# A two-layer decoder trunk on one core: the last expert pair added by one-hot matmuls, the embedding projection inside the expert loop

**Profiler page.** One profiled execution on the slowest core, in us unless ns is written; L12 is line 12 of the kernel. 1 busy time (PEld: TensorE's weight loads), 2 busy tenths in 40 slices (PEclk: granted clock), 3 DMA queues, 4 the chain that ended last, 5 costly groups with the idle time before them and its releaser, 6 DMA issues.

```text
span 1195.1 us, 14411 instructions
## 1 busy us (share of the span) xinstructions
PE 1090.0 (91%) x5746; PEld 587.0 (49%) x5746; DVE 357.4 (30%) x724; ACT 234.4 (20%) x546; POOL 118.4 (10%) x149
## 2 busy tenths in 40 slices
PE   7999999999899778779999999999989987877898
PEld 5434445547555444444444644344665544444443
DVE  2124135534531111112531314332363221111251
ACT  3230223222100000003442122332210000000330
POOL 9100110000111111101000000100021111110000
PEclk9999999999999999999999999999999999999999
DMA  9911101017799999996721231600779999999711
GB/s 287 331 72 70 71 1 71 1 53 283 296 413 420 422 421 420 420 384 247 281 78 70 98 117 40 170 1 18 256 273 390 420 421 421 421 421 419 284 62 44
DMA packets 66649, 280.49 MB, mean 235 GB/s; under 512 B 11256, under 2 KB 14568, under 8 KB 41000
## 3 DMA queue, kind: packets, MB, share of 16 engines
q1 hardware_dynamic: 52472, 252.00, 54.3%
q0 software_dynamic: 10304, 17.86, 4.2%
q10 hardware_dynamic: 3824, 9.96, 2.2%
HBM read 272.37 MB, written 24.18 MB: 248 GB/s over the span
## 4 chain that ended last, share of the span: by engine, by line
PE 66%; DMA 26%; DVE 4%; ACT 2%; SPq 1%; issue 1%; POOLq 0%; ACTq 0%; DVEq 0%
DMA ring<-in_moe_w_up_dram 23%; PE psum_banks L1561 10%; PE psum_banks L522 10%; PE psum_banks L1875 9%; PE psum_banks L453 8%; PE psum_banks L928 5%; PE psum_banks L1587 4%; PE psum_banks L920 3%; PE psum_banks L939 2%; PE psum_banks L532 2%; DMA ring<-in_ple_w_gate_dram 2%; PE psum_banks L632 2%; PE psum_banks L438 1%; PE psum_banks L578 1%; PE psum_banks L567 1%
## 5 line engine op out<-in xcount | busy, mean ns | idle before, releaser
L1561 PE MATMUL psum_banks<-ring,work 128*64 128x256 f32 x1952 | 231.3, 389 | 52.4 <-DMA ring<-in_moe_w_up_dram 35.3
L1561 PEld LDWEIGHTS psum_banks<-ring,work 128*64 128x64 f32 x1952 | 156.2, 140 | 133.8 <-issue 72.2
L1587 PE MATMUL psum_banks<-ring,work 128*64 128x512 f32 x512 | 116.9, 598 | 6.7 <-DMA ring<-in_moe_w_down_dram 3.6
L522 PE MATMUL psum_banks<-ring,aT 128*128 128x512 f32 x256 | 115.2, 607 | 3.8 <-DMA ring<-in_even_w_in_dram 3.8
L1875 PE MATMUL psum_banks<-ring,aT 128*128 128x512 f32 x256 | 113.0, 600 | 4.0 <-DMA ring<-in_ple_w_gate_dram 4.0
L453 PE MATMUL psum_banks<-ring,work 128*128 128x512 f32 x208 | 92.5, 603 | 0.8 <-ACT work L1130 0.8
L1604 DVE TENSOR_TENSOR work<-work,psum_banks 128x256 f32<-128x256 f32 x32 | 13.5, 421 | 241.4 <-ACT work L1623 241.3
L1523 POOL DMA_INDIRECT aT<-x_rows,x_row x32 | 32.9, 1027 | 493.8 <-DVE y_row L1498 274.2
L522 PEld LDWEIGHTS psum_banks<-ring,aT 128*128 128x128 f32 x256 | 49.0, 195 | 62.9 <-issue 62.9
L1875 PEld LDWEIGHTS psum_banks<-ring,aT 128*128 128x128 f32 x256 | 48.6, 192 | 62.9 <-issue 62.9
L1623 ACT ACTIVATE work<-psum_banks 128x256 f32<-128x256 f32 x32 | 12.3, 384 | 322.6 <-PE psum_banks L1561 322.6
(11 more groups left out here) (290 smaller groups left out, 1114.0 us busy)
## 6 DMA issues: line engine op xcount, KB each, us to landing
ring<-in_moe_w_down_dram SPq DMA_DIRECT2D x64, 1024.0 KB, 24.4
ring<-in_moe_w_up_dram SPq DMA_DIRECT2D x62, 1024.0 KB, 24.7
ring<-in_moe_w_gate_dram SPq DMA_DIRECT2D x60, 1024.0 KB, 25.4
ring<-in_even_w_in_dram SPq DMA_DIRECT2D x10, 1024.0 KB, 19.3
ring<-in_ple_w_gate_dram SPq DMA_DIRECT2D x8, 1024.0 KB, 18.0
ring<-in_odd_w_in_dram SPq DMA_DIRECT2D x7, 1024.0 KB, 11.8
ring<-in_even_w_out_dram SPq DMA_DIRECT2D x4, 1024.0 KB, 12.6
x_rows<-work ACTq DMA_DIRECT2D x8, 512.0 KB, 5.0
```

The lines of the kernel that those rows point to most:

```text
L522: last = pe.matmul(PS[:, bank, :], aT[:, c, P * t:P * (t + 1)], slot(n0 + c // 4, 4)[:, c % 4, :], start=(c == 0), stop=(c == KC - 1))
L1561: last = pe.matmul(PS[CAP * e:CAP * (e + 1), 4, FE * part:FE * (part + 1)], xT[:, q, c, CAP * e:CAP * (e + 1)], weights(l, it, q, 2 * part ...
L1587: last = pe.matmul(PS[CAP * e:CAP * (e + 1), 6 + n, :], hidT[:, q, f, CAP * e:CAP * (e + 1)], weights(l, it, q, 4 + e)[:, f, HALF * n:HALF ...
```

**Starting point.**

| what | value |
|---|---|
| median of 3 runs | 1198.2 us (1194.89 to 1202.43) |
| the profiled execution | 1196.86 us, span 1195.1 us |
| TensorE busy | 1090.0 us, 91% |
| VectorE, ScalarE, GpSimd busy | 357.4, 234.4, 118.4 us |
| moved by DMA | 280.49 MB, mean 235 GB/s |
| mean granted TensorE clock | 0.987 |

**Task.**

```python
def hierarchical_moe(x, ...):           # x: 512 tokens x 1024
    ...                                 # top-1 of 4 groups, top-2 of its 8 experts
    combine = jnp.einsum('tk,tke->te', p_e, jax.nn.one_hot(expert_id, N_EXPERTS, dtype=jnp.float32))
    h = jax.nn.silu(jnp.einsum('td,edf->tef', x, w_gate)) * jnp.einsum('td,edf->tef', x, w_up)
    h = h * combine.astype(h.dtype)[..., None]
    return jnp.einsum('tef,efd->td', h, w_down)      # 32 experts, f = 256

def reference(...):
    for i in range(DEPTH):              # 2 layers
        ...                             # mixers, h = h + mix
        m = rmsnorm(h, norm_ffn[i]).reshape(B * S, D)
        h = h + hierarchical_moe(m, ...).reshape(B, S, D)
        gate = jax.nn.sigmoid(rmsnorm(h, ple_norm[i]) @ ple_w_gate[i])
        h = h + gate * (p[i] @ ple_w_proj[i])        # p: 512 x 256
    return h
```

**Modification.**

- The rows of y_rows start as zeros, written once. Pair 15 (experts 30 and 31) is no longer stored there; `wpair` holds its one-hot places times the tokens' weights, is turned once in the loop, and a matmul with `ysb` gives each tile's part, which VectorE adds to h.
- The row loads of tiles 0 and 1 are asked for once pair 14's rows are stored and pair 15's hidden values are turned; tile 0's two rows are added inside pair 15's step.
- The projection's weights get the place that pair 2's third extra block leaves, loaded after that pair's up matmuls; its input `p` is loaded in pair 2's step, turned in pair 7's, and the eight parts of the projection are spread over pairs 8 to 14.
- A fourth extra block (pair 2's second up block) is loaded ahead of the loop, so 92 ring blocks are left for the experts, not 93. The loop now covers pairs 3 to 6, and pairs 7 to 15 are written out.
- Where the projection stood, TensorE does filler matmuls (`keep_busy_pe`), 10 and 5 of them.

The diff, cut to its core:

```diff
-        extra = (area(0, 8), area(8, 16), aflat[:, 2 * D:4 * D])
+        extra = (area(0, 8), area(8, 16), aflat[:, 2 * D:4 * D], area(52, 60))
...
-        gath = [area(k, k + 8).rearrange("p (k d) -> p k d", k=2) for k in (38, 46)]
-        late = (area(38, 42), area(42, 46))
+        gath = [v.rearrange("p (k d) -> p k d", k=2)[:, :, 0:D] for v in (area(46, 54), area(32, 44))]
...
+        wpair = area(30, 32).rearrange("p (t e s) -> p t e s", t=NT, e=2)
+        wpairT = area(54, 56)
+        pproj = aflat[:, 2 * D:4 * D].rearrange("p (k n) -> p k n", k=2)
+        y_zero = area(40, 44)
...
-        emb = area(20, 36).rearrange("p (m s) -> p m s", m=2 * NT)
+        emb = area(0, 16).rearrange("p (m s) -> p m s", m=2 * NT)
+        xn_tail = area(20, 36).rearrange("p (t d) -> p t d", t=NT)
...
+        def tail_dve(dve, chain, l):
+
+            u = 3 * l + 2
+            last_add_dve(dve, l, 0)
+            rows_add_dve(dve, l, 1, 0)
+            xn_dve(dve, chain, u, 0)
+            rows_add_dve(dve, l, 1, 1)
+            copy_aT_dve(dve, u, 0)
+            last_add_dve(dve, l, 1)
+            xn_dve(dve, chain, u, 1)
+            for t in (2, 3):
+                for k in range(2):
+                    rows_add_dve(dve, l, t, k)
+                if t == 2:
+                    copy_aT_dve(dve, u, 1)
+                last_add_dve(dve, l, t)
+                xn_dve(dve, chain, u, t)
+            copy_aT_dve(dve, u, 2)
+            copy_aT_dve(dve, u, 3)
 
         def out_norm_dve(dve, chain, l):
...
+            dve.wait_ge(y_zeroed, 16)
...
 
         def router_pe(pe, l):
-            embed_pe(pe, l)
-            keep_busy_pe(pe, 4, 10)
+            keep_busy_pe(pe, 4, 18)
...
+            chain.step(v.tensor_scalar(kept, rk, float((EXPERTS - 2) * CAP), None, ALU.is_lt))
...
+            chain.step(v.tensor_tensor(prob_rows[:, :, :], prob[:, :, :], kept, ALU.mult))
+            chain.link(v.tensor_reduce(prob_last[:, :, :], share, AX.X, ALU.add))
+            v.tensor_tensor(wpair, sel_b[len(CHUNKS) - 1][:, :, 2:4, :],
+                            prob_last[:, :, :].unsqueeze(3).to_broadcast([P, NT, 2, CAP]),
+                            ALU.mult).then_inc(pos_ready, 1)
...
-            for g in range(PAIRS):
+            for g in range(PAIRS - 1):
...
+            if proj:
+                embed_pe(pe, l)
+            for m in ms:
+                if m == 0:
+                    wpair_pe(pe, l)
+                project_pe(pe, l, m)
             pe.wait_ge(hid_ready, g + 1)
...
                 copy_xT(l, it + q, 1 - q, 1, dve)
+            else:
+                for k in range(2):
+                    rows_add_dve(dve, l, 0, k)
+            if 0 in ms:
+                dve.wait_ge(w_turned, l + 1)
+                nc.vector.tensor_copy(wpairT, PS[:, 1, :]).then_inc(w_copied, 1)
             dve.wait_ge(down_hi, g + 1)
             if not isinstance(it, int) or g >= 2:
 
...
             nc.scalar.activation(sgate[:, q, :], PS[:, 4, 0:FE], ACT.Silu).then_inc(silu_ready, 1)
+            if isinstance(it, int) and 2 * it + q == EXTRA_PAIR:
+                act.dma_start(psb[:, :, :], a["p"][l, 0].rearrange("(t q) d -> q t d", q=P)).then_inc(p_loaded, 16)
+            if proj:
+                act.wait_ge(p_turned, l + 1)
+                for k in range(2):
+                    nc.scalar.activation(pT[:, k, :], PS[:, k, :], ACT.Copy).then_inc(p_copied, 1)
+            for m in ms:
+                project_act(act, l, m)
+            if isinstance(it, int) and 2 * it + q == PAIRS - 1:
+                nc.scalar.activation(nmax[:, 0:1], eps[:, :], ACT.Sqrt)
             act.wait_ge(down_lo, g + 1)
             if not isinstance(it, int) or g >= 2:
...
+        STORES = (STEPS, STEPS - 1)
+        PROJ_PAIR = 7
+        PROJ = {8: (0,), 9: (1,), 10: (2,), 11: (3, 4), 12: (5,), 13: (6,), 14: (7,)}
...
         def y_load(eng, l, t):
 
-            if t < 2:
+            if t == 0:
                 for q in range(2):
-                    eng.wait_ge(y_stored[q], 16 * STEPS * (l + 1))
+                    eng.wait_ge(y_stored[q], 16 * STORES[q] * (l + 1))
+            elif t == 1:
+                eng.wait_ge(hid_turned, PAIRS * (l + 1))
             else:
-                eng.wait_ge(h_ready, NT * (3 * l + 1) + t - 1)
+                eng.wait_ge(*rows_added(l, t - 2, 1))
             eng.dma_start(gath[t % 2], y_rows.rearrange("(t p k) d -> t p k d", t=NT, k=2)[t]
...
+        def rows_added(l, t, k):
+
+            return row_used, 2 * NT * l + 2 * t + k + 1
+
+        def rows_add_dve(dve, l, t, k):
+            if k:
+                dve.wait_ge(*rows_added(l, t, 0))
+            else:
+                dve.wait_ge(rows_loaded_y[t % 2], 16 * (2 * l + t // 2 + 1))
+            nc.vector.scalar_tensor_tensor(out=h[:, t, :], in0=gath[t % 2][:, k, :], scalar=prob_rows[:, t, k:k + 1],
+                                           in1=h[:, t, :], op0=ALU.mult, op1=ALU.add).then_inc(row_used, 1)
+
+        def last_rows_pe(pe, l, t):
+
+            if t == 0:
+                pe.wait_ge(w_copied, l + 1)
+            for n in range(2):
+                if t == 0:
+                    pe.wait_ge((y_lo, y_hi)[n], PAIRS * (l + 1))
+                pe.matmul(PS[:, turn_bank(3 * l + 2, t, n), :], wpairT[:, P * t:P * (t + 1)],
+                          ysb[:, 1, HALF * n:HALF * (n + 1)], start=True, stop=True).then_inc(last_done, 1)
+
+        def last_add_dve(dve, l, t):
+
+            dve.wait_ge(*rows_added(l, t, 1))
+            for n in range(2):
+                dve.wait_ge(last_done, 2 * NT * l + 2 * t + n + 1)
+                part = h[:, t, HALF * n:HALF * (n + 1)]
+                nc.vector.tensor_tensor(part, part, PS[:, turn_bank(3 * l + 2, t, n), :],
+                                        ALU.add).then_inc(h_ready if n else out_half, 1)
...
+        def wpair_pe(pe, l):
+
+            pe.wait_ge(pos_ready, l + 1)
+            pe.wait_ge(p_copied, 2 * (l + 1))
+            for t in range(NT):
+                last = pe.transpose(PS[:, 1, P * t:P * (t + 1)], wpair[:, t, :, :].rearrange("p e s -> p (e s)"), ident[:, :])
+            last.then_inc(w_turned, 1)
+
+        def project_pe(pe, l, m):
+
+            t, n = m // 2, m % 2
+            pe.wait_ge(extra_loaded, 16 * (len(extra) + 1) * (l + 1))
+            if m == 1:
+                pe.wait_ge(w_copied, l + 1)
+            elif m >= 2:
+                pe.wait_ge(emb_copied, 8 * l + m - 1)
+            for k in range(2):
+                last = pe.matmul(PS[:, m % 2, :], pT[:, k, P * t:P * (t + 1)],
+                                 pproj[:, k, HALF * n:HALF * (n + 1)],
+                                 start=(k == 0), stop=(k == 1))
+            last.then_inc(emb_done, 1)
+
+        def project_act(act, l, m):
+            act.wait_ge(emb_done, 8 * l + m + 1)
+            nc.scalar.activation(emb[:, m, :], PS[:, m % 2, :], ACT.Copy).then_inc(emb_copied, 1)
 
         def ple_pe(pe, l):
-            ng = first[f"pgate{l}"]
-            turn_pe(pe, 3 * l + 2, 0)
+            ng, u = first[f"pgate{l}"], 3 * l + 2
+            last_rows_pe(pe, l, 0)
+            last_rows_pe(pe, l, 1)
+            keep_busy_pe(pe, 0, 10)
+            turn_pe(pe, u, 0)
+            keep_busy_pe(pe, 0, 5)
             pe.wait_ge(emb_copied, 8 * (l + 1))
...
             for m in range(2 * NT):
                 t, n = m // 2, m % 2
                 if m >= 4:
                     pe.wait_ge(*added(l, m - 4))
-                wait_aT(pe, 3 * l + 2, t)
+                wait_aT(pe, u, t)
+                if m < 2:
+                    for x in range(2):
+                        landed(pe, ng + 2 * m + x)
                 for c in range(KC):
                     last = pe.matmul(PS[:, m % 4, :], aT[:, c, P * t:P * (t + 1)],
                                      slot(ng + 2 * n + c // 4, 4)[:, c % 4, :],
                                      start=(c == 0), stop=(c == KC - 1))
                 last.then_inc(gate_done, 1)
+                if m < 2:
+                    wait_aT(pe, u, m)
+                    last_rows_pe(pe, l, m + 2)
                 if m < NT - 1:
-                    turn_pe(pe, 3 * l + 2, m + 1)
+                    turn_pe(pe, u, m + 1)
 
         def ple_act(act, chain, l):
...
                         pads_sp(sp)
+                        sp.wait_ge(const_ready, 2)
+                        sp.dma_start(y_rows.rearrange("(r p) d -> p r d", p=P),
+                                     y_zero.unsqueeze(1).to_broadcast([P, 2 * NT, D])).then_inc(y_zeroed, 16)
...
+                    if n == first[f"out{l}"] + SLOTS:
+                        extra_sp(sp, l, 3)
...
                     load(n)
                     n += 1
+                sp.wait_ge(gateup, PAIRS * l + EXTRA_PAIR + 1)
+                sp.dma_start(pproj, a["ple_w_proj"][l].rearrange("(c p) n -> p c n", p=P)).then_inc(extra_loaded, 16)
...
-                over_sp(sp, l)
```

(79 more changed lines are left out.)

99 lines of the change are left out of this document (37 added, 62 removed).

**Predicted.** Weight traffic bounds the expert loops, a serial chain the tail. A tail gain of 7.5 us less 1.3 of loop traffic and 1.7 of one-hot matmuls leaves about 4.5 a layer, 9 in all: 1189 us, range 1181 to 1198.

**Effect.** Change in run time: +0.38%.

The changed kernel takes 1203.05 us (median of 20 runs, 1199.35 to 1207.48), the kernel before 1198.01 us (20 runs): ratio 1.0038, 95% interval 1.0027 to 1.0050. The change costs 5 us where a gain of 9 was forecast. The profiled execution has a span of 1200.9 us, 5.8 us more than before.

What follows compares the result with a forecast made beforehand.

Steps and rivals of the forecast that it cites:

- the gate would start 20 us behind the last up blocks: Each layer's tail: with row loads queued behind blocks, the embedding gate starts near 20 us instead of 27.45, gaining 7.5.
- The one-hot matmuls among the gate matmuls: Embedding gate, each layer: four one-hot matmuls take 1.7 us off the gain; the gate matmuls otherwise run on.
- The loop, plus 1.3 us a layer: Expert loops: one block less, projection weights and 0.5 MB of p more, so the last up block arrives 1.3 us later.
- the spread projection fits in TensorE's idle time: Expert loops: the spread projection costs TensorE under 2 us a pair, which its idle time takes.
- the 14 us projection was not what held the tail: Behind the last pair's down matmuls: the 14.00 us projection lies inside TensorE's wait for a serial chain, not its cause.
- The rival that was named: Row loads queue longer, written-out pairs cost instruction fetches: no tail gain, loop loses 2 to 3 us a layer, 1204; no separate chance.

**Why the prediction was wrong.**

The main cause of the 5 us: both expert loops, from the first gate matmul to the last up block's arrival, became longer by 3.6 and 4.0 us and both routers by 0.7, while behind the loops next to nothing was won. There the wait for the embedding gate fell by only 3.1 and 3.9 us, and one-hot matmuls of 3.4 us then took that back. The forecast had these as plus 1.3, nothing, minus 7.5 and plus 1.7 a layer. The forecast was 9 us faster, the traces are 5.8 slower; of the 14.8 between them the wait for the gate is 8.0, the loops 5.0, the stretches from the gate on 2.7 and the routers 1.4, less 2.4 ahead of the first router that the change didn't make.

- **The step that failed: the gate would start 20 us behind the last up blocks instead of 27.45, as row loads only queue behind blocks.** It started at 23.6 (24.5 in layer 0, 1.5 of it lower clock). The row load of tile 0 waits until pair 14's scattered rows are stored. The prediction had it issued in time to stand just behind two down blocks and put no wait there, but that store takes 7.94 us while the weight stream runs down; the 3.38 us that the last store took in the kernel before were behind a stream that was nearly dry. The load was asked for 4.5 us behind the last up block, and the two gate blocks and tile 1's load stood behind it. Rows came at 9.3 and 19.0 us, not at 7.5 and 15.5. With tile 0's rows taken from a source that needs no store, they came at 7.9 and 15.8, the gate started at 20.4 and the kernel took 1197.0 us. With the wait kept and tile 1's rows merely asked for ahead of the first two gate blocks, the gate started at 21.0 and it took 1197.7 us, the time of the kernel before. So the late gate came from the wait and the order together, and either remedy returns most of it; even then no gain is left.
- **The one-hot matmuls among the gate matmuls, 1.7 us a layer, were mis-sized.** Four of them take twice 1.72 us; TensorE doesn't rest there, so layer 1's last stretch grew by 3.45 us (layer 0's by 2.66, where the kernel before had lost 1.7 us to a granted clock of 0.81). They had been priced at 0.43 us each; a 128x512 matmul of fp32 is two records, and 16 records of the gate in 6.87 us give 0.86 for one.
- **The loop, plus 1.3 us a layer, was mis-sized.** It had been reckoned as bytes at 2.6 us per MB in a stream that is bound from pair 0 on: one block less, the projection's weights and p more. Those bytes, with 0.1 MB of instructions, are 0.6 MB or 1.5 us at 407 GB/s, the rate of the later pairs. What it left out is that the stream is bound only later. In the first 45 us the loads follow the slots that pairs 0 to 2 release, and pair 2's blocks outside the ring release none. With a fourth such block SyncE had nothing to load for 11.7 us (before, and with three again, 5.3), and DMA fell to 215 GB/s at 40 us (before 344, with three again 347). In the first 75 us DMA moved 1.1 MB less than before, another 2.7 us: 4.2 us in all, where 3.6 and 4.0 were measured. Of the 1.1 MB, 0.7 to 0.8 belong to the fourth block.
  The runs that took one term away agree in direction but are near the noise: without the fourth block the kernel took 3.0 us more, 1.5 a layer where the bytes say 2.6; without the 1.5 MB in layer 1 it took 2.2 us less by the ratios and 3.5 by the medians, where the bytes say 3.9. No run separates the rest of the 1.1 MB. It is about what the window at 15 us lost (304 GB/s against 402). Just ahead of it the turning and down matmuls of pair 0 took 1.5 us longer, at a granted clock of 0.72 over 6 us, a mix of 1.2 and 2.4 GHz. TensorE had waited 1.3 us for VectorE just ahead of them, and had done so in the kernel before, where the clock stayed at 2.4. All six traces of some 1200 us with the changed kernel's loop show one such fall in each layer's first 35 us, in pair 0 or in pair 1, and the one trace of the kernel before shows none. Why is open.
- **The clock as a whole is a small part.** Within either kernel, by a line through 20 runs with the change and 39 without it, a mean granted clock lower by 0.001 goes with some 0.4 us more. The median run had 0.981 with the change and 0.983 without, so by that estimate up to 0.8 of the 5 us goes with the clock.
- **That the spread projection fits in TensorE's idle time was right.** With its matmuls cut to 4 columns in layer 1 the ratio stayed 1.0038. Its size, under 2 us a pair, holds for all pairs but pair 11, which does two of the eight parts, 3.4 us.
- **That the 14 us projection was not what held the tail was right too.** With it gone TensorE stood idle or did filler there, and the gate still waited for the rows. The old gap was not all chain of norm and turning, though: the first turned tile was ready at 1132.01 us, and the gate then waited to 1132.81 for one of its own blocks.
- **The router was left out of the sum.** Its filler, 4.1 us of matmuls, now ends after VectorE's choice and delays the ranking, 0.7 us a layer. The two traces show it, and no run took it away, so that this is the price is not shown by experiment.

The rival that was named, nothing gained in the tail and 2 to 3 us a layer lost in the loop, is nearly what happened, at 1203 against its 1204 us, but one of its two reasons was not: written-out pairs had little part, as the instruction queues moved 0.91 MB, before 0.67.

On the store, the Trainium skill, "DMA: Bandwidth & Descriptors", section "Latency and other measured facts", says that access to HBM takes longer under high load and that the receipt of the write dominates a transfer's fixed cost. The trace agrees in direction, with 7.94 us against 3.38 for stores of 0.26 and 0.30 MB, at 213 and 115 GB/s in all. How much of this is receipt and how much queueing no run here tells apart. The same page, section "Queues, rings and completion order", says that completion is not first in, first out for one issuing engine. Here too the order in the queue is only roughly the order of arrival: until the last up block landed, layer 1's loop had moved 93.0 MB before and 92.8 after, although it needs 0.6 MB more now. So at least 0.8 MB of the blocks queued behind that block had landed ahead of it in the kernel before, by this estimate.

**What to carry to other kernels.**

Price a transfer at the load under which it will run: the store's time at the old place, where the queue had nearly drained, was short by more than half. Where one queue carries both what the next step waits for and what is needed later, a wait at its head delays everything behind it, and the order inside it decides; moving one load ahead of two others in each layer was worth 4 to 5 us here. A preloaded block outside a ring saves the stream its bytes only if the stream is bound while its pair runs; otherwise it takes a slot's release away at the moment when loads wait for slots. Here 0.7 to 0.8 of a block's 1.05 MB came back as rest of the DMA engines.

**What the runs showed of the hardware.**

- A transfer's time to landing depends on what else is moving. A pair's scattered rows, of which some 0.3 MB moved, landed in 7.9 us with 213 GB/s in all and in 3.4 us with 115; the 30 such stores of the changed kernel took 7.6 to 10.6 us, 8.4 in the median. 1 MB of rows loaded by SyncE took 4.7 us with little ahead of it (1116.14 to 1120.88, 264 GB/s in all) and 12.2 us among the gate blocks (394 GB/s).
- ScalarE's function tables: the kernel before called the square root once, early, did four copies, and then ran square and square root with no further table load. With a copy and a branch between the early call and the norm, the square and the square root each had a table load again, 1.28 us. So the branch is the likely reason, which no run tests. Of these loads the one ahead of the root is in the chain of waits once tile 1's rows are early. The Trainium skill, "ScalarE: Activation LUTs", section "What ACT_TABLE_LOAD costs", has about 1283 ns for it, and the trace agrees with 1.28 us.
- In the run with tile 1's rows early, the granted clock fell to 0.57 in the window from 885 to 887 us, nearly all at the lower of its two levels (1.2 and 2.4 GHz), in the midst of dense work of pair 0. A down group of 3.65 us took 5.29. The trace of the kernel before showed no such fall there in either layer.
